# The row maximum written with its sign turned, and an opening that works by token tiles

### What does this kernel compute?

```python
def even_mix(x, w_in, w_out, sink, rw, state=None):
    B, T = x.shape[:2]
    p = x @ w_in
    qa, ka, va, pb = split_cols(p, EVEN_SPLIT)
...
def diff_attention(q, k, v, q_pos, lam, subln_g, lam_init):
...
        s = jnp.einsum('bqhmd,bshmd->bhmqs', qb, k).astype(jnp.float32) * HEAD_DIM ** -0.5
        s = s - slopes[None, :, None, None, None] * dist
        p = jax.nn.softmax(jnp.where(allowed, s, -jnp.inf), axis=-1)
        attn = p[:, :, 0] - lam * p[:, :, 1]
        return jnp.einsum('bhqs,bshe->bqhe', attn.astype(v.dtype), v)
```

### What does the change do?

The reduction of `maximum` writes the negated maximum itself (`negate=True`), and the second operation and its semaphore step go away.

`start` loads the tokens tile by tile in four groups (1, 2, 3 and 3 tiles), with only the 128 columns of the identity ahead of them; the first four weight slots of `project_even` are queued behind the tokens, and the other constants behind those. Four token tiles have room in the accumulator. ScalarE writes the rounded high part of each turned tile straight from the accumulator, VectorE subtracts it and writes the low part, and `m.x` itself is no longer written there. VectorE splits the first weight tile before the ninth token tile. `project_even` loses its rounding and subtracting of the operand, and its first product waits for the whole operand at once. Later, `join` adds high and low into the same place as before under another name.

```diff
 def rounded(m, ap):
+    if ap.dtype == F32R:
+        return ap
...
 def project_even(m, ring):
...
-            for u in range(tiles):
-                ring.load(sp, 0, u, True, lambda slot: loads(u, slot))
+            for u in range(SLOTS, tiles):
+                ring.load(sp, 0, u, True, lambda slot: even_loads(m, u, slot))
+            sp.wait_ge(m.consts_loaded, 16)
...
-                ready = (lambda k: pe.wait_ge(ring.x_split, ring.operands + k + 1)) if u == 0 else None
-                ring.multiply(pe, 0, u, lambda k: high[:, k, :], lambda k: m.x[:, k, :], ready)
+                if u == 0:
+                    pe.wait_ge(ring.x_split, ring.operands + 8)
+                ring.multiply(pe, 0, u, lambda k: high[:, k, :], lambda k: low[:, k, :])
...
-            for k in range(8):
-                nc.scalar.activation(rounded(m, high[:, k, :]), m.x[:, k, :], ACT.Copy).then_inc(ring.x_high, 1)
...
-                ring.split(dve, 0, 0, u, True)
-                if u == 0:
-                    for k in range(8):
-                        dve.wait_ge(ring.x_high, ring.operands + k + 1)
-                        nc.vector.tensor_tensor(rounded(m, m.x[:, k, :]), m.x[:, k, :], rounded(m, high[:, k, :]),
-                                                ALU.subtract).then_inc(ring.x_split, 1)
+                if u:
+                    ring.split(dve, 0, 0, u, True)
...
-def start(m):
+def start(m, ring):
...
+    groups = [range(0, 1), range(1, 3), range(3, 6), range(6, 9)]
...
-            sp.dma_start(m.const, io["consts"][:, 0:m.nconst]).then_inc(consts, 16)
-            sp.dma_start(natural[:, 0:8, :], io["x_prompt"][0].rearrange("(t p) d -> p t d", p=128))\
-              .then_inc(prompt, 16)
-            sp.dma_start(natural[0:TS, 8, :], io["x_sample"][0]).then_inc(sample, 16)
+            sp.dma_start(m.const[:, 0:128], io["consts"][:, 0:128]).then_inc(tokens[0], 16)
+            for g, held in enumerate(groups):
+                for t in held:
+                    if t < 8:
+                        sp.dma_start(natural[:, t, :], io["x_prompt"][0, t * 128:t * 128 + 128])\
+                          .then_inc(tokens[g], 16)
+            sp.dma_start(natural[0:TS, 8, :], io["x_sample"][0]).then_inc(tokens[3], 16)
+            for u in range(SLOTS):
+                ring.load(sp, 0, u, True, lambda slot: even_loads(m, u, slot))
+            sp.dma_start(m.const[:, 128:], io["consts"][:, 128:m.nconst]).then_inc(consts, 16)
...
+            for t in range(9):
+                n = 128 if t < 8 else TS + T - TE
+                act.wait_ge(turned, t + 1)
+                nc.scalar.activation(high[:, :, t * 128:t * 128 + n],
+                                     m.ps[:, (t % 4) * 1024:(t % 4) * 1024 + 1024]
+                                     .rearrange("p (k t) -> p k t", k=8)[:, :, 0:n], ACT.Copy).then_inc(raised, 1)
...
-                dve.wait_ge(turned, t + 1)
-                nc.vector.tensor_copy(m.x[:, :, t * 128:t * 128 + n],
-                                      m.ps[:, (t % 2) * 1024:(t % 2) * 1024 + 1024]
-                                      .rearrange("p (k t) -> p k t", k=8)[:, :, 0:n]).then_inc(moved, 1)
+                if t == 8:
+                    ring.split(dve, 0, 0, 0, True)
+                dve.wait_ge(raised, t + 1)
+                nc.vector.tensor_tensor(low[:, :, cols], m.ps[:, (t % 4) * 1024:(t % 4) * 1024 + 1024]
+                                        .rearrange("p (k t) -> p k t", k=8)[:, :, 0:n], high[:, :, cols], ALU.subtract)\
+                    .then_inc(moved, 1)
+            dve.wait_ge(moved, 9)
+            nc.vector.memset(m.om[:, 6:7], 0.0).then_inc(ring.x_high, 8)
+            nc.vector.memset(m.om[:, 7:8], 0.0).then_inc(ring.x_split, 8)
...
     def maximum(dve, t, i, h):
...
-        nc.vector.tensor_reduce(top[:, h:h + 1], m.ps[:, h * 1024:h * 1024 + t.nk], AX.X, ALU.max)\
-            .then_inc(*t.f.V[h].step("max"))
-        dve.wait_ge(t.f.V[h].sem, t.f.V[h].done(r, "max"))
-        nc.vector.tensor_scalar(low[:, h:h + 1], top[:, h:h + 1], -1.0, None, ALU.mult)\
+        nc.vector.tensor_reduce(low[:, h:h + 1], m.ps[:, h * 1024:h * 1024 + t.nk], AX.X, ALU.max, negate=True)\
             .then_inc(*t.f.V[h].step("low"))
```

More of the change, by code:

```diff
@@ L371, in join @@
 def join(m, pool, joined):
-    high = m.high.rearrange("p (k t) -> p k t", k=8)
+    high, low = rounded(m, m.high.rearrange("p (k t) -> p k t", k=8)), rounded(m, m.x)
+    whole = m.nc.alloc_sbuf_tensor_at("x_joined", [128, 8 * T], F32, offset=m.arena_at + 4 * m.x_at)
+    m.x_whole = whole[:, :]
     for k in range(8):
-        m.nc.gpsimd.tensor_tensor(m.x[:, k, :], rounded(m, m.x[:, k, :]), rounded(m, high[:, k, :]), ALU.add)\
+        m.nc.gpsimd.tensor_tensor(whole[:, k * T:k * T + T], low[:, k, :], high[:, k, :], ALU.add)\
             .then_inc(joined, 1)
@@ L395, with even_loads, project_even @@
 EVEN_TILES = list(range(4, 16)) + [18, 19, 16, 17, 0, 1, 2, 3]
-def project_even(m):
+def even_loads(m, u, slot):
+    w = weight_view(m.io["w_in_even"][0])
+    tile = EVEN_TILES[u]
+    if tile < 4:
+        return grouped_columns(slot, w, 0, tile)
+    at = {16: 512, 17: 640, 18: 2304, 19: 2432}.get(tile, 256 + 128 * tile)
+    return halves(slot, w[:, :, at:at + 128])
+def project_even(m, ring):
     nc, io = m.nc, m.io
-    w = weight_view(io["w_in_even"][0])
     p = m.p
     tiles = len(EVEN_TILES)
-    ring = m.linears.begin(m.ring, 2, tiles, tiles)
-    high = m.high.rearrange("p (k t) -> p k t", k=8)
+    high, low = rounded(m, m.high.rearrange("p (k t) -> p k t", k=8)), rounded(m, m.x)
     at = m.ring + RING
@@ L417, in project_even @@
     stored = nc.alloc_semaphore("b_shift_stored")
[L419 to L424, removed]
     with nc.Block() as block:
@@ L941, in vector @@
             low(7)
-def start(m):
+def start(m, ring):
     nc, io = m.nc, m.io
+    high = rounded(m, m.high.rearrange("p (k t) -> p k t", k=8))
+    low = rounded(m, m.x)
     natural = m.arena[:, m.work:m.work + 9 * D].rearrange("p (t d) -> p t d", t=9)
     rows = m.arena[:, m.work + 9 * D:m.work + 9 * D + 128]
-    consts = nc.alloc_semaphore("consts_loaded")
+    consts = m.consts_loaded = nc.alloc_semaphore("consts_loaded")
     params = nc.alloc_semaphore("params_loaded")
-    prompt = nc.alloc_semaphore("prompt_loaded")
-    sample = nc.alloc_semaphore("sample_loaded")
+    groups = [range(0, 1), range(1, 3), range(3, 6), range(6, 9)]
+    tokens = [nc.alloc_semaphore(f"tokens_loaded{g}") for g in range(len(groups))]
+    padded = nc.alloc_semaphore("tokens_padded")
     sinks = m.sinks_loaded = nc.alloc_semaphore("sinks_loaded")
@@ L958, in start @@
     moved = nc.alloc_semaphore("turned_moved")
+    raised = nc.alloc_semaphore("tokens_high")
     by_rows = [("mu", io["mu_b"], 14), ("w0", io["w0_b"], 4), ("a0", io["a0_b"], 4), ("kk", io["k_k_b"], 4),
@@ L965, in _ @@
         def _(sp):
-            sp.dma_start(m.const, io["consts"][:, 0:m.nconst]).then_inc(consts, 16)
-            sp.dma_start(natural[:, 0:8, :], io["x_prompt"][0].rearrange("(t p) d -> p t d", p=128))\
-              .then_inc(prompt, 16)
-            sp.dma_start(natural[0:TS, 8, :], io["x_sample"][0]).then_inc(sample, 16)
+            assert CONST["ident"][0] == 0
+            sp.dma_start(m.const[:, 0:128], io["consts"][:, 0:128]).then_inc(tokens[0], 16)
[8 more added lines that the diff above has]
+            sp.dma_start(m.const[:, 128:], io["consts"][:, 128:m.nconst]).then_inc(consts, 16)
         @block.scalar
@@ L985, in _ @@
                               io[src].rearrange("l (k p) -> (l k) p", p=128)).then_inc(params, 16)
[L986 to L990, removed]
+            nc.scalar.activation(m.om[:, 7:8], m.om[:, 7:8], ACT.Copy)
+            for t in range(9):
[4 more added lines that the diff above has]
+                                     .rearrange("p (k t) -> p k t", k=8)[:, :, 0:n], ACT.Copy).then_inc(raised, 1)
+                if t == 3:
+                    act.dma_start(m.sink, io["sink_a"].partition_broadcast(128).rearrange("p a h -> p (a h)"))\
+                       .then_inc(sinks, 16)
+                    for v, name in enumerate(("lam_q1_c", "lam_k1_c", "lam_q2_c", "lam_k2_c")):
+                        act.dma_start(m.lam_in[:, v, :], io[name].partition_broadcast(128).rearrange("p a h -> p (a h)"))\
+                           .then_inc(sinks, 16)
             act.wait_ge(sinks, 16 * 5)
+        @block.gpsimd
+        def _(pool):
+            nc.gpsimd.memset(natural[TS:TS + T - TE, 8, :], 0.0).then_inc(padded, 1)
         @block.vector
@@ L996, in _ @@
             nc.vector.memset(rows, 0.0).then_inc(cleared, 1)
-            nc.vector.memset(m.x[:, :, TE:T], 0.0)
             for t in range(9):
-                n = 128 if t < 8 else TS
-                dve.wait_ge(turned, t + 1)
-                nc.vector.tensor_copy(m.x[:, :, t * 128:t * 128 + n],
-                                      m.ps[:, (t % 2) * 1024:(t % 2) * 1024 + 1024]
```

(35 more changed lines are left out.)

### Where does the old version spend its time?

The page is one execution under the profiler, slowest core; times in us unless marked ns, Lnnn a source line. Parts: engine busy times, 40 slices in busy tenths (PEclk is TensorE's granted clock), DMA queues, the critical chain, the costliest instruction groups (busy, mean ns, idle before and its releaser), DMA issues. The chain is left out here.

```text
span 4015.2 us, 61405 instructions
## 1 busy us (share of the span) xinstructions
PE 3484.3 (87%) x26603; PEld 3173.9 (79%) x26603; DVE 1923.4 (48%) x3293; ACT 890.8 (22%) x1664; POOL 109.8 (3%) x51
## 2 busy tenths in 40 slices
PE   7988579968999999989996777787866899999996
PEld 6987369858999999989994445554546799999996
DVE  4416776535423232353213788887746532323245
ACT  1006311120301010102004444444431210101011
POOL 0010000002000000020000000000001100000001
PEclk9999589979999999999995688998887899999998
DMA  3101000021111111113210000002211011111111
GB/s 102 47 21 45 6 4 4 5 73 37 37 43 48 43 43 46 45 37 99 82 27 18 1 1 1 1 1 53 63 45 42 27 48 43 43 48 43 43 48 45
DMA packets 245730, 151.05 MB, mean 38 GB/s; under 512 B 33701, under 2 KB 239930, under 8 KB 244698
## 3 DMA queue, kind: packets, MB, share of 16 engines
q1 hardware_dynamic: 244504, 146.92, 12.3%
q10 hardware_dynamic: 962, 0.20, 0.0%
HBM read 127.08 MB, written 19.79 MB: 37 GB/s over the span
## 5 line engine op out<-in xcount | busy, mean ns | idle before, releaser
L239 PE MATMUL psum<-rounded,rounded 128*128 128x364 f32 x13464 | 2271.9, 330 | 66.0 <-DVE rounded L320 31.0
L239 PEld LDWEIGHTS psum<-rounded,rounded 128*128 128x128 f32 x13464 | 2256.1, 189 | 76.0 <-issue 64.4
L786 ACT ACTIVATE arena<-psum 128x1092 f32<-128x1092 f32 x64 | 69.4, 1084 | 1194.0 <-PE psum L239 1194.0
L800 DVE CAST rounded<-arena 128x1092 fp32r<-128x1092 f32 x64 | 46.7, 730 | 529.2 <-ACT arena L789 529.2
L225 DVE TENSOR_TENSOR rounded<-arena,rounded 128x1024 fp32r<-128x1024 f32 x187 | 276.7, 1479 | 6.5
L1554 PE MATMUL psum<-arena 64*64 64x64 f32 x8160 | 256.9, 220 | 23.9 <-POOL arena L1738 12.5
L1554 PEld LDWEIGHTS psum<-arena 64*64 64x64 f32 x8160 | 246.3, 136 | 35.4 <-DVE arena L1691 18.4
L2374 DVE TENSOR_SCALAR_CACHE_REDUCE arena<-arena 128x384 f16<-128x384 f32 (+6 forms) x231 | 265.4, 1149 | 4.3
L2139 PE MATMUL psum<-arena 128*128 128x128 f32 (+2 forms) x1424 | 217.3, 301 | 52.1 <-ACT arena L2206 50.1
L2139 PEld LDWEIGHTS psum<-arena 128*128 128x128 f32 (+1 forms) x1424 | 193.5, 210 | 77.0 <-issue 42.7
L223 DVE CAST rounded<-arena 128x1024 fp32r<-128x1024 f32 x187 | 128.6, 688 | 243.5 <-PE psum L239 229.2
(11 more groups left out here) (245 smaller groups left out, 2619.6 us busy)
## 6 DMA issues: line engine op xcount, KB each, us to landing
arena<-in_w_ff_up SPq DMA_DIRECT2D x128, 256.0 KB, 3.2
arena<-in_w_ff_down SPq DMA_DIRECT2D x128, 256.0 KB, 3.0
arena<-in_w_in_odd SPq DMA_DIRECT2D x44, 256.0 KB, 3.2
arena<-in_w_in_even SPq DMA_DIRECT2D x40, 256.0 KB, 3.4
x_kept<-arena SPq DMA_DIRECT2D x2, 4368.0 KB, 12.5
arena<-x_kept SPq DMA_DIRECT2D x2, 4368.0 KB, 13.4
arena<-in_x_prompt SPq DMA_DIRECT2D x1, 4096.0 KB, 18.0
arena<-in_cache_c_v SPq DMA_DIRECT2D x4, 1024.0 KB, 8.1
```

The source lines that it names most:

```text
L239: last = nc.tensor.matmul(m.ps[:, out:out + TB], rounded(m, w)[:, k, :], rounded(m, x(k))[:, b * TB:(b + 1) * TB], start=(k == 0 and n == ...
```

### How long did it take before?

| | |
|---|---|
| time, median of 3 runs | 4016.97 us (4011.05 to 4019.09) |
| the profiled execution | 4016.99 us, its span 4015.2 us |
| TensorE busy (matmul) | 3484.3 us, 87% |
| VectorE busy | 1923.4 us, 48% |
| ScalarE busy | 890.8 us, 22% |
| opening, 0 to 39.5 us | TensorE busy 10.76 us |
| attention of layer 1, 2200 to 2800 us | TensorE busy 150.11, 156.41 and 153.04 us of each 200 |

### Faster or slower?

Change in run time: -0.95%.

The changed kernel takes 3976.81 us (median of 4 runs, 3971.78 to 3979.64) against 4014.05 us for the kernel before (4 runs, 4011.05 to 4019.09). The ratio is 0.9905 (95% interval 0.9887 to 0.9922). The profiled execution took 3979.64 us, its span 3977.9 us.

What follows compares the result with a forecast made beforehand. The prediction took as path the opening before the first product and the sign change before the odd layer's exponentials: 15.5 + 20 = 35.5 us off 4017 gives 3981 us, 3967 to 3995 in 8 cases of 10.

Steps and rivals of the forecast that it cites:

- The opening: Before the first projection: the first product starts near 24 us instead of 39.54, 15.5 us earlier.
- the forecast added up 8.8: Opening, after the tokens land: last group's transposes, rounding, subtracting, first weight split, parameter copy and block's end, about 8.8 us.
- Its proportion: Opening's loads: about 5.8 MB landed by 19.36 us, so about 4.5 MB queued ahead of the weights lands near 15.2 us.
- What follows it is unchanged: After the first product: nothing changes, so the opening's 15.5 us are kept in full.
- It lies on the path nearly everywhere: Odd layer's attention: the sign change, about 0.19 us before each of 136 exponentials, delays the kernel nearly everywhere.
- the forecast's bound of 26 us: Odd layer's attention: removing 136 sign changes at 0.19 us each saves 26 us at most.
- the forecast's 20: Odd layer's attention: 20 us counted as saved, since TensorE's own work holds some rounds.
- The rival of the forecast: Attention's maximum: sign-turning reduction half as long again, adding 68 us, ending near 4044 us; slower by over 0.2%: 0.02.

### Why was the prediction right, and where it was right by luck?

The forecast was 3981 us, 3967 to 3995, and 3976.81 was measured, 37.2 us less than before. Both parts act where the forecast put them. By the trace, the opening gave 13.9 us at the end of the first weight tile, the attention of layer 1 gave 27.3 us more, and about 4 us were lost in stages that the change doesn't touch. The main cause of the outcome is the attention, where taking 136 sign changes out of the chain shortened it from 869.2 to 841.9 us, partly directly and partly through TensorE's clock; with the old opening and the negated maximum alone it took 847.9 us.

**The opening: right, and within a microsecond in this trace.** The forecast had the tokens landing near 15.2 us and the first product near 24 us, 15.5 us earlier; the trace shows landing near 16.2 us and the product at 24.85 us, 14.7 us earlier. What stands between the two took 8.7 us, where the forecast added up 8.8; the later landing is the miss. (Its proportion took all tokens as landed at 19.36 us; in the kernel before the sample's tokens landed at 20.07.) With the weights loaded and split only after the opening, the first product came at 29.63 us; with two token tiles in the accumulator instead of four, at 28.85. So 9.9 of the 14.7 us belong to the tokens (loaded in groups with less ahead of them, worked on tile by tile), of which four tiles instead of two are worth 4.0, and 4.8 to the early weights. The size is less sure than the one trace makes it look: three more traces with the very same opening (the old maximum in both units, or in one) had the first product at 25.89, 26.05 and 27.42 us, with the tokens landing up to 2.1 us later. The trace of the change is the earliest of the four, so the close hit is partly luck, and the 4.0 and 4.8 us may be 1 to 2 us too high.

**"What follows it is unchanged": wrong, by about 4.6 us.** The first weight tile took 0.8 us longer, since TensorE came out of its wait at 1.2 GHz and stayed there for some 5 us instead of 3. Up to the attention another 1.6 us of the gain was lost, and behind it 2.2 us, for the most part where the granted clock fell at another place than before, though one step of about 0.5 us came at full clock in both kernels. The Trainium skill ("TensorE: Matmul & The Clock Gate", Part 1) says of TensorE's clock that "the default state is throttled, and activity releases the throttle". The trace agrees for the first tile: the clock stood at 0.50 when the first product began after a wait of 4.1 us, and at 1.00 from 31 us on, under matmuls without a gap.

**"It lies on the path nearly everywhere": the step that did not hold.** A round takes 128 queries in two units, each with a maximum, a sign change and an exponential. The forecast read the path from ScalarE's idle time, of which 276.4 of 276.7 us ended with the sign change. That tells what released ScalarE last, not what the round waits for. At full clock one round shows both cases: from the first unit's maximum to the second's it stayed 4.05 us, because VectorE then waits 0.36 instead of 0.14 us for TensorE's product with the values, and from the second unit's to the next first one it fell from 6.08 to 5.90 us. The direct gain stays below the forecast's bound of 26 us, but its size is known only roughly: 14.2 us by the intervals between maxima in which neither trace shows the lower clock, 11 to 17 us if the clock's part estimated below is taken off the 27.3, and about 21 us by the timed runs at equal granted clock, corrected with 0.25 us for each microsecond at the lower clock (33 us gained by the whole change, 12 by the new opening with the old maximum). Whether the forecast's 20 was too high stays open.

**A term was missing: the clock.** It stood at 1.2 GHz for 259.1 us of the attention instead of 300.7. Two traces with the same instructions in this stage, one with 23.1 us more at the lower clock, differ by 6.6 us, 0.285 us for each; another such pair gives 0.40, and the 29 executions of the unchanged kernel give 0.25 over the whole program. So 41.6 us less are worth an estimated 10 to 17 us, and 12 at 0.285. With the 14.2 us of the direct gain that comes to 26 of the 27.3, where the forecast had 20. The total was met within 2 us by luck: in the attention 7.3 us more came than were counted, and they stood against a smaller gain of the opening (13.9 us at the end of its first tile, not 15.5) and 3.8 us that were lost again elsewhere.

**Is the clock's share the change's own?** With the negated maximum, four traces show 252 to 276 us at the lower clock, at four different starts of the stage; with the sign change in both units, or in the second, three show 301 to 324; with it in the first unit alone one shows 273. That ties it to the shorter chain. But the gains don't add up: the new opening with the old maximum took 4010.47 us, only 3.1 us less than before, though its first product came 13.7 us earlier, and the negated maximum with the old opening took 10.3 us less. Both parts together give 37, their single gains 13. The traces place the difference (24.6 us by them): 12.6 in the attention, 5.1 between the first weight tiles and the attention, 3.3 behind it, and 3.6 in the opening itself, where the tokens don't always land at the same time. In the attention the time at the lower clock was 41.6 us less with both, but 24.9 less and 23.1 more with each alone, a difference of 39.8 us that at 0.285 explains 11 of the 12.6; elsewhere the instructions are the same. The timed runs say that this is not the whole of it: the opening alone had a granted clock of 0.915 to 0.919 in its 12 runs and both parts together 0.921 or 0.922 in four, but at equal clock both are still worth about 33 us and each alone about 12, so that some 10 us of the difference are left. Why the opening alone runs into more of the lower clock, and what the rest of the difference is, stays open.

**Which link costs more.** With the first unit's sign change put back the kernel took 3991.53 us, with the second's 3997.36. The second costs more, as the rounds say, but the first is not free: its attention was 10.1 us longer, of which the clock explains 3.9 at 0.285, and at equal clock the timed runs put the first at about 10 us and the second at about 13. One round at full clock therefore doesn't speak for all: even at full clock 11 of 32 intervals from the first maximum to the second gained 0.16 us or more.

**The rival of the forecast**, a reduction made slower by turning the sign, did not come: a mean of 851 ns, with and without.

### What carries over to other kernels?

The wait that ends an engine's idle time is not yet on the path of the round: follow the next operation of the same round on the engine that has no gap, and count the link once per place where nothing else is waited for. Where TensorE is busy about three quarters of a stage, its granted clock is part of the price of every link: compare the same intervals at full clock first, and then the timed runs at equal granted clock; what neither explains is open, and not the clock's by default. Two parts of a change timed singly need not add up to their sum then, so time them together as well.

### What was not expected of the hardware?

The kernel before, unchanged, took 4011.5 to 4031.1 us in the 29 runs beside the experiments; such a spread is as large as half of the change. Its granted clock goes with it, from 0.922 in one of the fastest to 0.913 in the slowest. In this attention, a third of the time passes at 1.2 GHz, and one microsecond of it costs only an estimated 0.25 to 0.40 us. Loading the tokens in nine pieces with the weights queued behind them did not move data faster than the one large load: 302 GB/s over the first 24 us, against 309 GB/s over the first 19.3 us before. What it changed is that the first tokens could be used from 5.26 us on.
